# A decoder step on eight cores: the second residual in pieces of 256 columns, weight splits between the pieces of the first layer input, half of the first x transfer ahead of the weights, and one new value block written later

### Which function is being tuned?

```python
def decoder_layer(x, pool_hist, conv_hist, start, attend, lp):
    h = rmsnorm(x, lp['g_mix_pre'])
    proj = h @ lp['w_in']                      # 2048 x 4096: u, q, k, v
    u, qkv = proj[..., :POOL_DIM], ...
    q, k = rope(...), rope(...)
    pooled = pool_mix(u, pool_hist, start, lp['w_pool'], lp['pool_scale'])
    attn = attend(q, k, v)
    mix = concatenate([pooled, attn]) @ lp['w_out']
    x = x + rmsnorm(mix, lp['g_mix_post'])
    f, new_conv = conv_ffn(rmsnorm(x, lp['g_ffn_pre']), ...)   # gate, up: 2048 x 5632; down: 5632 x 2048
    x = x + rmsnorm(f, lp['g_ffn_post'])
    return x, k, v, new_pool, new_conv
```

### Which lines change?

- The first half of the first `xT` transfer (block 0, 258 KB) is issued ahead of the first weight pair, the second half behind it, and ScalarE makes `hT` of block 0 before it splits pair 0.
- `EARLY_SPLITS` is 6: the splits of pairs 4 and 5 stand inside the loop over the 16 blocks, no longer behind it.
- New value rows of chunk 4 (`evict_new(4)`) are made after pair (7, 7), on VectorE ahead of `decode_sums`, and no longer after (4, 7).
- The x2 stage works in 8 pieces of 256 columns where it had 4 of 512; three go ahead of the gate chunk and five beside its pairs; the squares of `x2` move to gate pairs 1, 2, 4, 5, and the square root behind pair 6; the first pairs of the gate chunk are split at other points.
- `gelu`, `gate_times_up` and both splits of f come two pairs later for the first chunk of f.

```diff
...
 RING = 4
+EARLY_SPLITS = RING + 2
 SQ = 7
...
-EVICT_NEW_AT = {(1, 0): 0, (1, 4): 1, (4, 7): 4, (5, 7): 5}
+EVICT_NEW_AT = {(1, 0): 0, (1, 4): 1, (7, 7): 4, (5, 7): 5}
+X2_SQUARES_AT = (1, 2, 4, 5)
 MIX_BY_ROWS = 12
...
         raw_in = {slot: sem("raw_in_%s%d" % slot) for slot in w_slots}
...
         xT_loaded = [sem(f"xT_loaded{i}") for i in range(8)]
...
         head_hi, head_ready = sem("head_hi"), sem("head_ready")
...
         row_ready = sem("row_ready")
...
+        def late_by(up):
+            return 2 if up == 0 else 0
         def rope(eng, x, tab, a, b):
...
             stored = 0
+            sp.dma_start(xT_in[:, 0], xT[:, 0]).then_inc(xT_first, 16)
             for s in range(PAIRS):
...
-                if s < RAW:
-                    for m in (s,) if s < RAW - 1 else range(s, KT // 2):
-                        sp.dma_start(xT_in[:, 2 * m:2 * m + 2], xT[:, 2 * m:2 * m + 2]).then_inc(xT_loaded[m], 16)
+                if s == 0:
+                    sp.dma_start(xT_in[:, 1], xT[:, 1]).then_inc(xT_loaded[0], 16)
+                elif s < RAW:
+                    sp.dma_start(xT_in[:, 2 * s:2 * s + 2], xT[:, 2 * s:2 * s + 2]).then_inc(xT_loaded[s], 16)
                 if s == RAW - 1:
...
-            def transpose_rows(n):
-                pe.wait_ge(x2_ready, n + 1)
-                for a in (2 * n, 2 * n + 1):
-                    out = open_bank(pe, ("hT", a))
-                    for e in range(2):
-                        k = 2 * a + e
-                        mm = pe.transpose(out[:, e * ROWS:(e + 1) * ROWS], x2[:, k * P:(k + 1) * P], ident[0:ROWS, 0:ROWS])
-                    mm.then_inc(done(("hT", a)), 1)
+            def transpose_rows(a):
+                pe.wait_ge(x2_ready, a + 1)
+                out = open_bank(pe, ("hT", a))
+                for e in range(2):
+                    k = 2 * a + e
+                    mm = pe.transpose(out[:, e * ROWS:(e + 1) * ROWS], x2[:, k * P:(k + 1) * P], ident[0:ROWS, 0:ROWS])
+                mm.then_inc(done(("hT", a)), 1)
...
                     s += 1
-                    if (stage, c) == ("gate", 0) and i in (1, 2):
-                        transpose_rows(i + 1)
+                    if (stage, c) == ("gate", 0) and i + 2 < KT // 2:
+                        transpose_rows(i + 2)
...
             for k in range(KT):
-                if k % 2 == 0:
-                    if k // 2 < RING:
-                        split_hi(k // 2)
-                    if k == 0:
-                        act.wait_ge(gpre_in, 16)
+                if k % 2 == 0 and k // 2 < EARLY_SPLITS and k > 0:
+                    split_hi(k // 2)
+                if k == 0:
+                    act.wait_ge(gpre_in, 16)
+                    act.wait_ge(xT_first, 16)
+                else:
                     act.wait_ge(xT_loaded[k // 2], 16)
...
                 act.activation(hT[:, k, 0], xT_in[:, k], ACT.Copy, scale=gpre_sb[:, k:k + 1]).then_inc(h_hi_done, 1)
+                if k == 0:
+                    split_hi(0)
                 if k >= 3 and k % 2:
...
                         evict_own(c)
-                split_hi(s + RING)
+                if s + RING >= EARLY_SPLITS:
+                    split_hi(s + RING)
                 if c == 0 and i == 6:
...
                     square_result(result(act, ("mix", n))[0:ROWS], n, ssq2)
-                if s + RING <= P_FFN:
+                if s + RING <= P_FFN + 1:
                     split_hi(s + RING)
             square_root(2)
-            for n in range(NN):
-                if n == 0:
-                    split_hi(P_FFN + 1)
-                split_rows_hi(2 * n)
-                split_rows_hi(2 * n + 1)
-                if n < NN - 2:
-                    split_hi(P_FFN + n + 2)
+            split_hi(P_FFN + 2)
+            split_rows_hi(0)
+            split_rows_hi(1)
+            split_hi(P_FFN + 3)
+            split_rows_hi(2)
...
                         act.activation(root[:, :], var[:, :], ACT.Sqrt)
-                    if (stage, c, i) == ("up", 0, 0):
-                        square_root(3)
                     if (i == 7 and stage == "gate" and c > 0) or (stage, c, i) == ("up", 0, 1):
...
                     s += 1
-                    if (stage, c) == ("gate", 0) and 2 <= i < NN + 2:
-                        act.wait_ge(x2_ready, i - 1)
-                        square_result(x2[:, (i - 2) * NB:(i - 1) * NB], i - 2, ssq3)
+                    if (stage, c) == ("gate", 0) and i + 3 < KT // 2:
+                        split_rows_hi(i + 3)
+                    if (stage, c) == ("gate", 0) and i in X2_SQUARES_AT:
+                        n = X2_SQUARES_AT.index(i)
+                        act.wait_ge(x2_ready, 2 * n + 2)
+                        square_result(x2[:, n * NB:(n + 1) * NB], n, ssq3)
+                    if (stage, c, i) == ("gate", 0, 6):
+                        square_root(3)
                     if stage == "up" and i == (4 if c == 0 else 2):
...
                     up = up_done_at(stage, c)
-                    if up is not None and i == 1:
+                    if up is not None and i == 1 + late_by(up):
                         gelu(up)
-                    if up is not None and i == 3:
+                    if up is not None and i == 3 + late_by(up):
                         split_f(up)
...
             for k in range(KT):
-                if k % 2 == 0 and k // 2 < RING:
+                if k % 2 == 0 and k // 2 < EARLY_SPLITS and k > 0:
                     split_lo(k // 2)
...
                                          ALU.mult, ALU.subtract).then_inc(h_ready, 1)
+                if k == 0:
+                    split_lo(0)
                 if k >= 5 and k % 2:
...
                     evict_kv(c)
-                split_lo(s + RING)
+                if s + RING >= EARLY_SPLITS:
+                    split_lo(s + RING)
                 if c == 0 and i == 6:
...
-            def row_factor(sq, n_sq, n, meanwhile=None):
+            def row_variance(sq, n_sq):
...
                 dve.tensor_scalar(col[:, 8:9], col[:, 4:5], -0.5, None, ALU.mult)
-                if meanwhile:
-                    meanwhile()
+            def row_factor(n):
                 dve.wait_ge(root_done, n)
...
                 dve.tensor_tensor(dst[:, cols], bank_of(name)[0:ROWS], by[:, cols], ALU.mult).then_inc(free(name), 1)
-            def mixed_rows(n):
-                times_gain(x2, gain, ("mix", n), n, 1 + n)
-                dve.drain().then_inc(mixed, 1)
...
                     times_gain(x2, gain, ("mix", n), n, 1 + n)
-            def add_residual(n):
-                if n == NN - 1:
-                    times_gain(x2, gain, ("mix", n), n, 1 + n)
-                    dve.drain().then_inc(mixed, 1)
-                cols = slice(n * NB, (n + 1) * NB)
+                if s + RING == P_FFN + 1:
+                    split_lo(P_FFN + 1)
+            def add_residual(a):
+                cols = slice(a * 2 * P, (a + 1) * 2 * P)
                 dve.scalar_tensor_tensor(x2[:, cols], x2[:, cols], col[:, 7:8], x_res[:, cols], ALU.mult, ALU.add)
...
-            row_factor(ssq2, 4, 2)
+            row_variance(ssq2, 4)
+            row_factor(2)
             dve.wait_ge(own_again, 16)
             add_residual(0)
-            split_lo(P_FFN + 1)
             add_residual(1)
-            for n in range(NN):
-                split_rows_lo(dve, 2 * n)
-                if n < NN - 2:
-                    split_lo(P_FFN + n + 2)
-                split_rows_lo(dve, 2 * n + 1)
-                if n < NN - 2:
-                    add_residual(n + 2)
+            split_rows_lo(dve, 0)
+            add_residual(2)
+            split_rows_lo(dve, 1)
+            split_lo(P_FFN + 2)
+            split_rows_lo(dve, 2)
+            add_residual(3)
+            split_lo(P_FFN + 3)
...
-                row_factor(ssq3, 8, 3)
+                row_factor(3)
                 dve.tensor_tensor(col[:, 11:12], col[:, 7:8], valid, ALU.mult)
...
                 for i in range(8):
+                    if (stage, c, i) == ("gate", 0, 6):
+                        row_variance(ssq3, 8)
                     if (stage, c, i) == ("gate", 0, 7):
...
                         evict_up(c)
+                    if (stage, c, i) == ("gate", 0, 1):
+                        times_gain(x2, gain, ("mix", NN - 1), NN - 1, NN)
+                        dve.drain()
+                    if (stage, c) == ("gate", 0) and i + 4 < KT // 2:
+                        add_residual(i + 4)
+                    if (stage, c) == ("gate", 0) and i + 3 < KT // 2:
+                        split_rows_lo(dve, i + 3)
                     split_lo(s + RING)
...
                     up = up_done_at(stage, c)
-                    if up is not None and i == 2:
+                    if up is not None and i == 2 + late_by(up):
                         gate_times_up(up)
-                    if up is not None and i == 4:
+                    if up is not None and i == 4 + late_by(up):
```

(9 more changed lines are left out.)

### What does the profiler show before the change?

The page is one execution under the profiler, slowest core; times in us unless marked ns, Lnnn a source line. Parts: engine busy times, 40 slices in busy tenths (PEclk is TensorE's granted clock), DMA queues, the critical chain, the costliest instruction groups (busy, mean ns, idle before and its releaser), DMA issues.

```text
span 763.1 us, 10057 instructions; the slowest of 8 cores (756.4 to 763.1 us)
## 1 busy us (share of the span) xinstructions
PE 722.3 (95%) x3604; PEld 473.2 (62%) x3604; DVE 551.0 (72%) x596; ACT 470.9 (62%) x597; POOL 176.0 (23%) x165
## 2 busy tenths in 40 slices
PE   4979999999989999999699999999999999999995
PEld 3657786777657676676355665666656565565653
DVE  4742337633383116788888989899999989899996
ACT  6731227532355113668587787878778777877874
POOL 0002407242021400000013513315050421405040
PEclk9999999999999999999999999999999999999998
DMA  8835536769893999979999999999999999999993
GB/s 262 279 114 161 167 113 200 256 186 328 260 275 118 308 342 315 332 213 340 343 331 320 335 338 318 340 319 343 322 338 339 317 341 314 346 315 340 336 328 100
DMA packets 59288, 215.43 MB, mean 282 GB/s; under 512 B 7069, under 2 KB 7069, under 8 KB 58902
## 3 DMA queue, kind: packets, MB, share of 16 engines
q1 hardware_dynamic: 53704, 194.49, 78.1%
q0 software_dynamic: 5392, 20.29, 8.3%
q10 hardware_dynamic: 144, 0.02, 0.0%
HBM read 213.43 MB, written 1.34 MB: 281 GB/s over the span
## 4 chain that ended last, share of the span: by engine, by line
PE 75%; issue 8%; DMA 5%; DVE 5%; ACT 2%; DVEq 2%; SPq 1%; POOLq 1%; POOL 0%; ACTq 0%
PE ps L515 22%; PE ps L517 22%; PE ps L516 22%; DMA region_a<-xT 3%; DMA h_reg<-pairs 2%; DVE w_lo L1081 2%; PE ps L548 2%; PE ps L606 1%; PE ps L637 1%; PE ps L680 1%; PE ps L748 1%; PE ps L761 1%; PE ps L783 1%; ACT w_hi L829 1%; SPq L475 1%
## 5 line engine op out<-in xcount | busy, mean ns | idle before, releaser
L1081 DVE TENSOR_TENSOR w_lo<-w_raw,w_hi 128x1024 fp32r<-128x1024 f32 x143 | 180.6, 1279 | 146.3 <-ACT w_hi L829 132.8
L829 ACT ACTIVATE w_hi<-w_raw 128x1024 fp32r<-128x1024 f32 x143 | 150.1, 1057 | 151.3 <-PE ps L517 145.6
L515 PE MATMUL ps<-w_hi,hT 128*128 128x512 f32 (+1 forms) x320 | 130.7, 408 | 20.1 <-DVE hT L1103 10.9
L515 PE MATMUL ps<-w_hi,h_hi 128*70 128x512 f32 x352 | 139.6, 397 | 5.4 <-DVE w_lo L1081 5.1
L517 PE MATMUL ps<-w_hi,h_lo 128*70 128x512 f32 x352 | 139.0, 395 | 0.0
L516 PE MATMUL ps<-w_lo,h_hi 128*70 128x512 f32 x352 | 138.6, 394 | 0.0
L517 PE MATMUL ps<-w_hi,hT 128*128 128x512 f32 (+1 forms) x320 | 127.9, 400 | 0.0
L516 PE MATMUL ps<-w_lo,hT 128*128 128x512 f32 (+1 forms) x320 | 127.8, 399 | 0.0
L1081 DVE TENSOR_TENSOR w_lo<-h_reg,w_hi 128x1024 fp32r<-128x1024 f32 x84 | 105.8, 1283 | 11.5 <-ACT w_hi L829 10.1
L829 ACT ACTIVATE w_hi<-h_reg 128x1024 fp32r<-128x1024 f32 x84 | 88.3, 1058 | 20.6 <-PE ps L517 18.8
L515 PEld LDWEIGHTS ps<-w_hi,hT 128*128 128x128 f32 (+1 forms) x320 | 59.1, 185 | 44.9 <-issue 17.6
(11 more groups left out here) (205 smaller groups left out, 869.1 us busy)
## 6 DMA issues: line engine op xcount, KB each, us to landing
w_raw<-pairs SPq DMA_DIRECT2D x143, 512.0 KB
h_reg<-pairs SPq DMA_DIRECT2D x84, 512.0 KB, 17.7
region_a<-pairs SPq DMA_DIRECT2D x64, 512.0 KB, 17.3
region_k<-pairs SPq DMA_DIRECT2D x37, 512.0 KB, 16.4
region_v<-pairs SPq DMA_DIRECT2D x32, 512.0 KB, 17.4
region_a<-xT SPq DMA_DIRECT2D x8, 516.0 KB, 16.3
wp<-w_pool POOLq DMA_DIRECT2D x1, 1024.0 KB, 5.5
cst<-consts SPq DMA_DIRECT2D x1, 807.0 KB, 23.8
```

The lines of the kernel that those rows point to most:

```text
L515: pe.matmul(out, hi, w[0], start=first, stop=False)
L829: act.activation(w_hi[:, s % RING], slot, ACT.Copy).then_inc(hi_ready, 1)
L1081: dve.tensor_tensor(w_lo[:, s % RING], raw(s), w_hi[:, s % RING].bitcast(F32), ALU.subtract).then_inc(lo_ready, 1)
```

### How fast was the old version?

| what | value |
|---|---|
| median of 3 runs | 767.46 us (765.94 to 768.21) |
| profiled execution | 764.94 us; span of the slowest core (core 2) 763.1 us; the 8 cores 756.4 to 763.1 us |
| granted TensorE clock, mean of each core | 0.984 to 0.993 |
| busy share of the span | PE 95%, DVE 72%, ACT 62%, POOL 23% |
| matmuls and weight loads | 3604 each |
| moved by DMA | 215.43 MB, 282 GB/s over the span |
| DMA share from 345 us to 735 us, by stretches | 0.99 to 1.02, at 317 to 345 GB/s |
| DMA share from 43 us to 125 us, by stretches | 0.29 to 0.54 |
| TensorE idle from 365 us to 381 us (the x2 stage) | 16.00 less 9.02 busy |
| TensorE idle from 721 us to 750 us (the end of the weights) | 29.00 less 28.95 busy |

### Did it help?

New time over old: 0.9884, so faster.

The changed kernel takes 759.46 us (median of 4 runs, 758.20 to 760.25), against 767.39 us (765.94 to 768.21) for the kernel before in the same set of runs. The ratio is 0.9884, with a 95% interval of 0.9858 to 0.9909. By the medians that is 7.9 us less, inside the predicted range and 3.5 us short of the predicted gain. The ratio is not the quotient of the two medians (0.9897); by it the gain is 8.9 us (7.0 to 10.9). Some runs of the experiments were slow, with one die at a lower clock (two of the seven of the opening alone, near 846 us); ratios leave them out, and the medians of those experiments don't.

What follows compares the result with a forecast made beforehand. TensorE was taken to pace the kernel up to about 345 us, the full weight stream afterwards. Opening 3, splits 6 and value rows 4 sum to 13 us, less 1.5 us given back: 756 us, range 751 to 762.

Steps and rivals of the forecast that it cites:

- Early time reaches the end: Before 345 us: TensorE, not the weight stream, sets the pace, so moving it ahead there should move the end.
- The opening, 9 us forecast: Kernel start: 3 us from an earlier TensorE start plus 6 us from splitting pairs 4 and 5 inside the loop.
- the earlier first matmul: Opening: with 258 KB of x first, TensorE starts near 8 us where it started at 10.90; 3 us.
- the gap behind the fourth pair: From 38 us: TensorE idles 4.72 of 5 us; splits inside the loop gain 6 us, slow clock afterwards included.
- The low clock behind the gap: The 17 us after the idle time at 38 us run at clock 0.92, costing 1.4 us more.
- the x work is done before the pair lands: Opening: with 258 KB first, x work is estimated to finish before weight pair 0 lands.
- The value rows, 4 us forecast: Additions at 225.11 to 228.05 us, moved beside exponentials: 3 us of idle and some of the clock, 4 us.
- The x2 stage, 0 forecast: x2 stage, 7 us idle: 256-column pieces may save TensorE 2 to 3 us; stream full, so 0 at the end.
- What the sum set against the gains: Whole kernel: 1.5 us taken off the 13 us for what other cores and smaller new waits give back.
- the full stream rules the late stages: From 345 us on: the weight stream is full, so later TensorE gains should mostly turn into waits for weights.

### Why the gain was real and smaller than forecast

**The main cause.** The kernel is 7.9 us faster (767.39 to 759.46 us) because TensorE loses less time in two places ahead of 300 us, where the weight stream has room. With only the opening changed (half of the first x transfer ahead of the weights, the splits of pairs 4 and 5 inside the loop over the x blocks) the kernel was 4.3 us faster (interval 2.6 to 6.0), with only the new value rows of chunk 4 made later 3.1 us (1.8 to 4.4). The new x2 stage is worth nothing that shows: with the old stage put back the kernel took 762.33 us, beside 762.31 us for the whole change on the same chip. The two parts alone sum to 7.4 us. The whole is 8.9 us by its ratio (7.0 to 10.9), so the sum fits within the intervals.

**Early time reaches the end: right.** The prediction said that TensorE, not the stream, paces the kernel up to 345 us, and that what it gains there moves the end. Each early part alone moved the end by about what it moved TensorE: on one chip, the sums of squares behind the first pairs start at 55.40 us with the opening alone and at 60.15 us with the value rows alone, which is 4.75 us, and the opening is worth 4.3 us at the end.

**The opening, 9 us forecast: mis-sized.** This is the term that failed. TensorE was 5.15 us earlier behind it (60.60 to 55.45 us, medians of the 8 cores), of which 1.80 us from the earlier first matmul (10.90 to 9.10 us, where 3 us were forecast) and 3.35 us from the gap behind the fourth pair (where 6 us were). The gap was read from the slowest core alone, and that core was the extreme. The waits of TensorE between 30 and 60 us in the kernel before, on that core (2) and on cores 0 and 7 (us in total, times, longest):

```profile
PE ps L515 <- DVE w_lo L1081: 4.7, 1, 4.7
```

```profile
PE ps L515 <- DVE w_lo L1081: 2.4, 1, 2.4
```

```profile
PE ps L515 <- DVE w_lo L1081: 1.4, 1, 1.4
```

The eight cores waited 1.4, 1.9, 2.0, 2.4, 2.8, 3.1, 3.6 and 4.7 us. The low clock behind the gap, 0.92 on that core and another 1.4 us of the forecast, did not come on every core either: from 43 to 60 us cores 0, 4, 6 and 7 ran at 1.00, cores 1, 3 and 5 at 0.96, 0.90 and 0.93. The start was mis-sized because the first weight pair lands later when 258 KB go ahead of it: as the median of the 8 cores ScalarE could begin to split it at 6.69 us where it had begun at 5.23 us, and TensorE still has the high and the low split (1.06 and 1.22 us) to wait for. That the x work is done before the pair lands, as forecast, was right on all 8 cores.

**The value rows, 4 us forecast: right.** These additions held VectorE ahead of a low split that TensorE waited for. TensorE was 3.7 us further ahead behind them, and alone they were worth 3.1 us. The additions now stand beside the decode exponentials, and no new wait shows in their place.

**The x2 stage, 0 forecast: the number right, the reason wrong.** The prediction granted the smaller pieces 2 to 3 us on TensorE and let the full stream swallow it. With the stream relieved (22 MB less moved, so that part of the late weights is stale), the kernels with the new and with the old stage took 755.91 and 756.05 us: TensorE had gained nothing of that size that a stream could swallow. From its first transpose of `x2` to its first transpose of the gate it took 26.5 us with the new stage and 26.7 us with the old one (medians of the 8 cores in the first two traces), though its idle time fell by about 2 us. Less idle time was hardly less time; the number of matmuls, 88, is the same. In the first pair of traces (the kernel before, core 0, then the changed kernel, core 0), the columns being stretch, length, busy time of PE, PEld, DVE, ACT and POOL, clock, DMA share and GB/s:

```profile
365.20:391.70 26.50, 20.43 (x88) 11.71 (x89) 22.33 (x40) 19.57 (x39) 0.19 (x1) 0.94 0.98 322
```

```profile
358.10:384.60 26.50, 22.64 (x88) 12.50 (x89) 22.01 (x43) 19.02 (x38) 0.19 (x1) 0.87 1.00 333
```

Here the clock fell from 0.94 to 0.87, but in a pair of traces of the new and the old stage on another chip it was 0.94 for both and the stretch was 26.50 us all the same, so the clock isn't the reason. What hardly changed in any of the four is VectorE's busy time, 22.0 to 22.3 of the 26.5 us. And the last wait of TensorE ahead of the gate transposes ends, in both traces and on all 8 cores, with a low split of VectorE. Core 0 before and after, 1.44 us ahead of the gate transposes in both:

```profile
390.27 0.45 PE L515 MATMUL ps<-w_hi,h_hi 128*70 128x512 f32 x1 [1.60 <-DVE w_lo L1081]
```

```profile
383.20 0.46 PE L524 MATMUL ps<-w_hi,h_hi 128*70 128x512 f32 x1 [0.57 <-DVE w_lo L1094]
```

So a low split of VectorE fixes the end of the stretch in both kernels. That the length comes from VectorE's whole list of work, which the change puts in another order and hardly shortens, is what these numbers suggest; no run took work off VectorE there, so this part is argued and not shown.

**What the sum set against the gains: 1.5 us for the other cores and small new waits.** Two things are measured in its place.

First, the stretch between the first gate transpose and the last matmul grew from 359.35 to 361.25 us (the median over the cores of each core's length; in the median start and end it shows as 1.15 us). The added time lies at the end of the weights. The end of this stretch on core 0, before and after:

```profile
720.00:750.80 30.80, 30.80 (x139) 18.40 (x138) 29.26 (x27) 24.40 (x31) 9.27 (x6) 1.00 0.78 254
```

```profile
720.00:746.00 26.00, 24.18 (x104) 13.25 (x103) 23.23 (x22) 19.74 (x26) 5.38 (x5) 1.00 0.71 240
```

TensorE had no idle time there and now has 1.82 us, and the chain of waits of this core now goes through two weight transfers of 23.44 and 19.12 us. So the full stream costs the changed kernel about 2 us here. How early TensorE comes does not settle it: in the same trace the two cores that came earliest to the gate transposes (382.1 and 382.7 us) kept 359.0 and 358.9 us, and with the opening alone, on another chip, the four cores that came at 384.5 to 385.1 us kept 358.9 to 359.9 us. Why some cores fall behind stays open. On the chip where the kernel before takes 772.94 us the stretch was 364.60 us, and relieving the stream gave 6.4 us (762.31 to 755.91 us). That is what the full stream costs the changed kernel there. It isn't shown to be gain taken back: the kernel before was not run with the relieved stream, and on that chip the change gained as much as on the first (ratios 0.9873 and 0.9884). So the statement that the full stream rules the late stages is right for the changed kernel; how far it holds for the kernel before was not measured.

Second, from the first head's probabilities to the last head's product some cores took about 41 us and others about 43.5 us, in every kernel. In the traces of the kernel before, of the changed kernel (two) and of the opening alone, the 13 cores with 43.1 to 44.0 us had a granted clock of 0.50 in the first 5 us of this stretch, the 19 with 40.7 to 41.3 us had 0.87 to 1.00. Two of eight cores took over 43 us before, six after. The median length grew by 2.4 us, from 40.95 to 43.35 us, which moved the median end by 1.25 us. Behind the opening alone, which leaves these heads as they are, three of eight took over 43 us, and in the second trace of the changed kernel, on another chip, two of eight. So six of eight is not a fixed property of the changed kernel; whether the change makes the longer stretch more frequent, these runs don't settle.

**The time within its range.** The sum named 13 us of early gains and 1.5 us of losses; TensorE was 8.9 us ahead behind the two early places, and lost 2.4 us later to things that the sum did not name. That 759.46 us lies in the range of 751 to 762 us is owed in part to the width of the range: its largest term, the opening, was nearly twice too large.

### What carries over to other kernels?

Read the size of a gap on every core before counting it: the page of a profile shows the slowest core, and what made it the slowest is often the very gap that you want to remove. Where two limits lie close, an early gain can be cut by the second one; compare the length of the late stage, not only its start, on every core, and relieve the second limit in runs of their own, of the kernel before too, to see what it costs each. Idle time that vanishes while the stretch keeps its length is no gain: check the length of the stretch, the engine that ends its last wait, and the busy time of that engine.

### What did the runs show of the hardware?

The speed of the stream differs a little between chips. Over 400 to 700 us, with the 16 DMA engines at a share of 1.00, core 0 of the changed kernel got 330 GB/s in its first set of runs and 327 GB/s on the chip where the kernel before took 772.94 us:

```profile
400.00:700.00 300.00, 298.25 (x1337) 179.29 (x1335) 279.52 (x241) 235.42 (x249) 89.91 (x64) 1.00 1.00 330
```

```profile
400.00:700.00 300.00, 298.36 (x1336) 179.27 (x1335) 279.39 (x239) 233.81 (x246) 87.73 (x64) 1.00 1.00 327
```

On all the cores it was 329 to 333 GB/s in the two traces of the first set, 326 to 328 GB/s in the two traces with the full stream on the slower chip, and 331 to 333 GB/s on the third chip. The means of the changed kernel's cores are 330.0 and 327.6 GB/s. This difference of 0.7% over the roughly 390 us of full stream is an estimated 2.8 us, beside the 3.35 us by which the late stages differ (364.60 less 361.25 us); that it is the whole reason is not shown. The Trainium skill, HBM Reference, section Specifications (TRN2), has two cores share a domain's bandwidth, about 358 GB/s for each; the 327 to 330 GB/s measured here with all eight cores streaming lie 8 to 9% below it, and the measurement decides.

TensorE's lower clock level shows in the chain of waits as well as in the clock column. In the changed kernel (core 4) a matmul of 512 columns takes 0.23 us in the chain just behind a wait that ends at 283 us, then 0.43 us from 290 to 298 us, and 0.23 us again from 300 us on. The Trainium skill, TensorE: Matmul & The Clock Gate, section "Wait — 56ns, not 53.3ns?", has 426.7 ns at 1.2 GHz, which agrees, and 215.7 ns at 2.4 GHz, where this trace has 0.23 us, and the measurement decides.
